# Delta rule on TensorE: position-indexed matrices on the opposite half of the partitions, and crossed and straight 64x64 products sent in turn

## What was changed

The products of TensorE fall in two kinds. "Crossed" ones read one half of the partitions and write the other: `AabT`, `AakT`, `AqbT`, `AqkT`, `Vt`, `RH`, `S` and `Y`. All others stay straight. With that every matrix whose rows are positions lies on the half opposite to its head, and those with rows of channels lie on the head's own half. The number and size of the products stay as they were, and so do the orders of VectorE and ScalarE.

`PE_GROUPS` joins some stages with `|`. The stages of a group first take all their waits, then `together` sends their products in turn, a pair of heads at a time, always from the stage with the fewest columns sent. Joined are `AabT|Z32|RH+`, `AakT|X32`, `D2|RH` and `D8|S` in every half, `Z64|Vt` for q = 0 and `U|Vt` for q = 1. In `Z64|Vt`, `U|Vt` and `D8|S` the order of the half stays as it was but for the mixing; `X32` and `AakT` share a place, and so do `AabT` and the two stages behind it.

```diff
@@ -1453,8 +1453,10 @@
 
 
 
-PE_HALF = [("AabT Z32 RH+ X32 AakT D2 RH AqbT Z64 Vt X64t D4 U w D8 S X4 Y+ Y AqkT centred ss squares").split(),
-           ("AabT Z32 RH+ X32 AakT D2 RH AqbT Z64 kinv X64t D4 U Vt D8 S X4 spread Y+ Y bonus AqkT g").split()]
+PE_GROUPS = [("AabT|Z32|RH+ AakT|X32 D2|RH AqbT Z64|Vt X64t D4 U w D8|S X4 Y+ Y AqkT centred ss squares").split(),
+             ("AabT|Z32|RH+ AakT|X32 D2|RH AqbT Z64 kinv X64t D4 U|Vt D8|S X4 spread Y+ Y bonus AqkT g").split()]
+PE_HALF = [[name for group in half for name in group.split("|")] for half in PE_GROUPS]
+CROSSED = ["AabT", "AakT", "AqbT", "AqkT", "Vt", "RH", "S", "Y"]
@@ -2191,18 +2193,31 @@
                         tu, qu, user = USES[before]
                         wait_made(qu, tu, LAST_OUT.get(user, user))
 
-                def product(out, terms, opens=True, closes=True):
+                def product(out, terms, crossed, done, opens=True, closes=True):
+
 
                     alone = opens and closes and len(terms) == 1
                     for n, (l, r) in enumerate(terms):
                         for j in range(HP):
-                            for h in HALF:
+                            for i, h in enumerate(HALF):
                                 by = masks[h, ID] if r is None else r[h, j]
-                                last = pe.matmul(out[h, j, :], l[h, j], by, start=alone or (opens and n == 0 and j == 0),
+                                last = pe.matmul(out[HALF[1 - i] if crossed else h, j, :], l[h, j], by, start=alone or (opens and n == 0 and j == 0),
                                                  stop=alone or (closes and n == len(terms) - 1 and j == HP - 1))
-                    if not closes:
-                        last.then_inc(opened, 1)
-                    return last
+                            if n == len(terms) - 1 and j == HP - 1:
+                                last.then_inc(done, 1)
+                            yield out.shape[2]
+
+                def together(*products):
+
+
+                    sent = [next(x) for x in products]
+                    while products:
+                        i = sent.index(min(sent))
+                        n = next(products[i], None)
+                        if n is None:
+                            products, sent = products[:i] + products[i + 1:], sent[:i] + sent[i + 1:]
+                        else:
+                            sent[i] += n
 
                 def intra(q, t, stage):
                     m = M[q]
...
                     wait_bank_free(t, q, stage)
-                    b = result(t, q, stage)
                     if stage == "AabT":
                         wait_hats("a", "b")
-                        last = product(b, [(m["bT"], I_aT(m))])
+                        term = m["bT"], I_aT(m)
                     elif stage == "AqbT":
                         wait_hats("b")
                         wait_for(hats_pool[q], full_turns(t))
-                        last = product(b, [(m["bT"], m["rT"])])
+                        term = m["bT"], m["rT"]
...
                     elif stage == "X64t":
                         wait_made(q, t, "Z64", "Xt32")
-                        last = product(b, [(m["Z64"], m["Xt"])])
-                    last.then_inc(mm[q], 1)
+                        term = m["Z64"], m["Xt"]
+                    yield 0
+                    yield from product(result(t, q, stage), [term], stage in CROSSED, mm[q])
 
                 turns = {"opened": 0}
 
-                def open_bank(b, term):
-
-                    turns["opened"] += 1
-                    product(b, [term], closes=False)
-
                 def with_state(q, t, stage):
 
                     m = M[q]
-                    b = result(t, q, stage.rstrip("+"))
-                    if stage in ("RH+", "Y+", "U", "S"):
+                    opens, closes = stage not in OPENED, not stage.endswith("+")
+                    if opens:
                         wait_bank_free(t, q, stage.rstrip("+"))
+                    else:
+                        wait_for(opened, turns["opened"])
                     if stage == "RH+":
                         wait_made(q, t, "AakT", "Vt")
-                        open_bank(b, (m["AakT"], m["Vt"]))
-                        return
-                    if stage == "Y+":
-                        open_bank(b, (state_in(t, q), m["rT"]))
-                        return
-                    if stage in OPENED:
-                        wait_for(opened, turns["opened"])
-                    if stage == "RH":
+                        terms = [(m["AakT"], m["Vt"])]
+                    elif stage == "Y+":
+                        terms = [(state_in(t, q), m["rT"])]
+                    elif stage == "RH":
                         if is_samples(t):
                             wait_for(smp_in, 16)
                         elif q == 1:
                             wait_for(dve_out[0], at(t, DVE_OUT[0], "S"))
                         elif not is_first(t):
                             wait_for(dve_out[1], at(t - 1, DVE_OUT[1], "S"))
-                        last = product(b, [(aT(m), state_in(t, q))], opens=False)
+                        terms = [(aT(m), state_in(t, q))]
                     elif stage == "U":
                         wait_made(q, t, "X64t", "RH")
-                        last = product(b, [(m["Xt"], m["RH"])])
+                        terms = [(m["Xt"], m["RH"])]
                     elif stage == "S":
                         wait_made(q, t, "Bt", "Kt", "U")
-                        last = product(b, [(m["Bt"], m["U"]), (m["Kt"], m["Vt"])])
+                        terms = [(m["Bt"], m["U"]), (m["Kt"], m["Vt"])]
                     else:
                         wait_made(q, t, "AqbT", "AqkT", "U")
-                        last = product(b, [(m["U"], m["AqbT"]), (m["Vt"], m["AqkT"])], opens=False)
-                    last.then_inc(mm[q], 1)
+                        terms = [(m["U"], m["AqbT"]), (m["Vt"], m["AqkT"])]
+                    if not closes:
+                        turns["opened"] += 1
+                    yield 0
+                    yield from product(result(t, q, stage.rstrip("+")), terms, stage in CROSSED, mm[q] if closes else opened, opens, closes)
 
                 def finish(t, part):
                     W = width(t)
@@ -2339,19 +2350,21 @@
                 def half(t, q):
 
                     tb, qb = chunk_before(t, q)
-                    for step in PE_HALF[q]:
-                        if not runs(step, t, q):
+                    def of_ring(step):
+                        if step.rstrip("+") in WITH_STATE:
+                            return with_state(qb, tb, step)
+                        return intra(qb, tb, step) if step in MERGE else intra(q, t, step)
+
+                    for group in PE_GROUPS[q]:
+                        steps = [s for s in group.split("|") if runs(s, t, q)]
+                        if not steps:
                             continue
-                        if step.rstrip("+") in WITH_STATE:
-                            with_state(qb, tb, step)
-                        elif step in MERGE:
-                            intra(qb, tb, step)
-                        elif step in INTRA:
-                            intra(q, t, step)
-                        elif step in FINISH:
-                            finish(t - 1, FINISH.index(step))
+                        if steps[0].rstrip("+") in WITH_STATE + MERGE + INTRA:
+                            together(*[of_ring(s) for s in steps])
+                        elif group in FINISH:
+                            finish(t - 1, FINISH.index(group))
                         else:
-                            prepare(t + 1, step)
+                            prepare(t + 1, group)
 
                 prepare(FIRST, "w", "ss", "kinv")
                 schedule(half)
```

More of the change, by code:

```diff
@@ L2224, in intra @@
                         wait_for(hats_pool[q], full_turns(t))
-                        last = product(b, [(m["bT"], m["rT"])])
+                        term = m["bT"], m["rT"]
                     elif stage == "AakT":
                         wait_hats("a", "k")
-                        last = product(b, [(m["kT"], I_aT(m))])
+                        term = m["kT"], I_aT(m)
                     elif stage == "AqkT":
@@ L2231, in intra @@
                         wait_for(hats_pool[q], full_turns(t))
-                        last = product(b, [(m["kT"], m["rT"])])
+                        term = m["kT"], m["rT"]
                     elif stage == "Vt":
                         wait_z(pe, t)
-                        last = product(b, [(chunk_of(t, zv(t, 8, 4), q), None)])
+                        term = chunk_of(t, zv(t, 8, 4), q), None
                     elif stage == "D2":
                         wait_made(q, t, "Dt", "D")
-                        last = product(b, [(m["Dt"], m["Dp"])])
+                        term = m["Dt"], m["Dp"]
                     elif stage == "D4":
```

(16 more changed lines are left out.)

## What the kernel has to compute

```python
def step(S, inp):
    r_t, w_t, k_t, v_t, kk_t, a_t = inp
    sa = jnp.einsum('bhvk,bhk->bhv', S, -kk_t)
    S = (S * w_t[:, :, None, :] + sa[..., None] * (kk_t * a_t)[:, :, None, :]
         + v_t[..., None] * k_t[:, :, None, :])
    return S, jnp.einsum('bhvk,bhk->bhv', S, r_t)
...
s_last, y = lax.scan(step, s0, (tm(r4), tm(w4), tm(k4), tm(v4), tm(kk), tm(a4)))
```

## The kernel as it stood

| what | value |
|---|---|
| time, median of 2 runs | 1208.27 us (1199.83 to 1216.71) |
| the profiled execution's own time | 1202.8 us |
| its span on the slowest core | 1200.9 us |
| PE, DVE, ACT, POOL busy over the span | 89%, 65%, 46%, 30% |
| 600 to 700 us (delta rule) | PE 90.63, DVE 69.48, ACT 57.94, POOL 29.76 us busy; granted clock 1.00 |
| 640.14 to 653.45 us (half turn, q = 0) | 13.31 us: PE 12.06, DVE 8.89, ACT 9.03 busy |
| 653.45 to 667.00 us (most of the half turn, q = 1) | 13.55 us: PE 12.46, DVE 10.07, ACT 5.74 busy |

### One profiled run, no edit

One profiled execution on the slowest core, in us unless ns is written; L12 is line 12 of the kernel. 1 busy time (PEld: TensorE's weight loads), 2 busy tenths in 40 slices (PEclk: granted clock), 3 DMA queues, 4 the chain that ended last, 5 costly groups with the idle time before them and its releaser, 6 DMA issues. The chain is left out here.

```text
span 1200.9 us, 33742 instructions; the slowest of 8 cores (1188.6 to 1200.9 us)
## 1 busy us (share of the span) xinstructions
PE 1071.8 (89%) x14354; PEld 1027.4 (86%) x14354; DVE 778.9 (65%) x1544; ACT 547.0 (46%) x1121; POOL 362.3 (30%) x524
## 2 busy tenths in 40 slices
PE   6899799999998376998989999899987999999996
PEld 6799799999987266888888888888886999999996
DVE  5677777945548824675676676766564678886553
ACT  5243233235533145555665556655442554444352
POOL 0002598800965003222232222342223023331000
PEclk9899899999988687999999999999999999999998
DMA  7625552555532610112200100111000645556631
GB/s 210 207 72 119 141 175 87 126 144 148 121 95 71 153 47 2 33 54 71 70 23 22 41 25 24 34 33 34 18 3 11 228 141 181 189 175 193 193 110 37
DMA packets 124966, 115.84 MB, mean 96 GB/s; under 512 B 30464, under 2 KB 111488, under 8 KB 124800
## 3 DMA queue, kind: packets, MB, share of 16 engines
q1 hardware_dynamic: 124816, 113.68, 33.4%
HBM read 95.77 MB, written 16.71 MB: 94 GB/s over the span
## 5 line engine op out<-in xcount | busy, mean ns | idle before, releaser
L1015 PE MATMUL in_pp<-in_x_hi,in_w_hi 128*128 128x416 f32 (+1 forms) x352 | 133.2, 379 | 29.5 <-DVE in_w_lo L815 29.5
L1016 PE MATMUL in_pp<-in_x_lo,in_w_hi 128*128 128x416 f32 (+1 forms) x352 | 126.9, 361 | 0.0
L1017 PE MATMUL in_pp<-in_x_hi,in_w_lo 128*128 128x416 f32 (+1 forms) x352 | 126.7, 360 | 0.0
L2201 PE MATMUL rw_ring<-rw_XD,rw_Dpt 64*64 64x128 f32 (+1 forms) x1584 | 94.6, 257 | 20.6 <-DVE rw_XD L1922 18.3
L2062 ACT COPY rw_XD<-rw_ring 128x256 f32<-128x256 f32 x132 | 48.8, 369 | 124.5 <-PE rw_ring L2201 121.0
L2201 PEld LDWEIGHTS rw_ring<-rw_XD,rw_Dpt 64*64 64x64 f32 x1584 | 75.9, 134 | 29.3 <-DVE rw_XD L1922 16.3
L1015 PEld LDWEIGHTS in_pp<-in_x_hi,in_w_hi 128*128 128x128 f32 x352 | 69.6, 198 | 34.2 <-DVE in_w_lo L815 22.0
L1894 DVE STREAM_TRANSPOSE rw_Dpt<-rw_XD 128x256 f32<-128x256 f32 x99 | 43.8, 443 | 78.0 <-ACT rw_XD L2062 78.0
L742 ACT ACTIVATE home_zo<-in_zrow,in_rest 128x416 f32<-128x416 f32 (+1 forms) x50 | 31.8, 636 | 136.5 <-issue 76.8
L815 DVE TENSOR_TENSOR in_w_lo<-home_raw,in_w_hi 128x1024 fp32r<-128x1024 f32 x38 | 61.4, 1615 | 48.8 <-ACT in_w_hi L709 48.3
L1376 PE MATMUL tail_bank<-tail_xn_hi,tail_w_hi 128*128 128x264 f32 (+1 forms) x272 | 79.0, 290 | 0.1
(11 more groups left out here) (442 smaller groups left out, 3196.8 us busy)
## 6 DMA issues: line engine op xcount, KB each, us to landing
home_raw<-in_w_in SPq DMA_DIRECT2D x38, 512.0 KB, 4.9
early_raw<-in_w_gate SPq DMA_DIRECT2D x15, 512.0 KB, 3.4
early_raw<-in_w_val SPq DMA_DIRECT2D x15, 512.0 KB, 3.3
scratch_zr<-home_zo SPq DMA_DIRECT2D x36, 208.0 KB, 2.6
home_raw<-in_w_down SPq DMA_DIRECT2D x8, 512.0 KB, 4.2
early_raw<-in_w_down SPq DMA_DIRECT2D x8, 512.0 KB, 4.5
home_raw<-scratch_zr SPq DMA_DIRECT2D x7, 576.0 KB, 5.1
home_raw<-in_w_gate SPq DMA_DIRECT2D x7, 512.0 KB, 3.4
```

What stands on the lines that cost most here:

```text
L1015: pe.matmul(out, wh[:, k, :], of_slot(xh, x, k), start=(k == 0), stop=False)
L1016: pe.matmul(out, wh[:, k, :], of_slot(xl, x, k), start=False, stop=False)
L1017: mm = pe.matmul(out, wl[:, k, :], of_slot(xh, x, k), start=False, stop=(k == KD - 1))
L2201: last = pe.matmul(out[h, j, :], l[h, j], by, start=alone or (opens and n == 0 and j == 0), stop=alone or (closes and n == len(terms) - 1 ...
```

## Timing with the edit

New time over old: 1.011, so slower.

The changed kernel takes 1213.73 us (median of 11 runs, 1209.37 to 1249.17) against 1201.46 us for the kernel before (10 runs). The ratio, in which disturbed runs are left out, is 1.011, with a 95% interval from 1.0079 to 1.0141: 1.1% slower, where a small gain was forecast. The profiled execution took 1217.31 us.

What follows compares the result with a forecast made beforehand. TensorE seemed to bound the delta rule, though not everywhere, as its chain waits for VectorE. Of 90 us hidden little counted after AabT's delay: 0 to 10 us gain, most likely about 3, so 1205 us, range 1172 to 1240 us.

Steps and rivals of the forecast that it cites:

- The two heads of a stage already run side by side, and crossed and straight products run beside each other too: TensorE: products on different halves start 0.01 us apart; crossed and straight ones were expected to use different array quarters and overlap.
- Of 2.7 us hidden per half turn little counts: Delta rule: groups hide 2.7 us of TensorE's time per half turn, 90 us over 33 if all counted; little does.
- at full clock the change is worth 0 to 0.3 us per half turn: Delta rule: expected net gain of 0 to 0.3 us per half turn, 0 to 10 us in all, most likely about 3.
- Hiding S behind D8 gains nothing, since X4 waits for VectorE: From D8 to X4 2.35 us pass, 1.09 us of matmul, then copy, transpose and add; hiding S there gains nothing.
- AabT's wait for the add of X4 and its sharing with RH+ eat the gain: Start of a half turn: AabT waits 0.64 us past its old start, its last product 0.46 us more, delaying VectorE 1.1 us.
- at most 1.8 us: Per half turn: the most that hiding Z32, X32, RH and Vt could win, set against VectorE starting 1.1 us late.
- The sum ended there: Whole delta rule: hidden work less AabT's delay gave 0 to 10 us gain, most likely about 3, with no further term.
- The way to a slower time was that the four quarters do not run together, 1238 us: AabT, RH+ and Z32 still take 1.8 us, D8 up to 0.9 us later; slower by over 2% had chance 0.23.
- the reciprocal in q = 1: Half turns with q = 1: only 0.46 us is lost behind q = 0, but this reciprocal holds what is won.

## Afterwards

### Why the prediction was wrong

The forecast was a gain of 0 to 10 us, 3 most likely. The kernel became 1.1% slower (ratio 1.011), about 12 us.

The measured outcome is the sum of three things. The crossed placement by itself gains 15.9 us: with all stages placed so and none joined, the kernel took 1185.56 us. Joining AabT with Z32 and RH+ gives 11.6 us of that back: with this one group added it took 1197.11 us. Joining the others as well makes the changed kernel, 1213.73 us, and of these last 16.6 us about 15 are the clock: TensorE's busy share from 600 to 800 us fell from 90% to 74%, and a core spent 42 us at the lower of the two granted levels in the delta rule, 2 us before. When idle time of the changed kernel was filled with 12 wide products per turn that nobody reads, the clock came back and the time fell to 1198.53 us.

The low stretches came with the other groups and not with AabT's: with all of them joined but AabT sent alone the kernel took 1204.18 us and had 35 us low; with AabT's group alone joined it had 6 us.

Point by point:

- *The two heads of a stage already run side by side, and crossed and straight products run beside each other too.* Right. D8 and both terms of S together take 1.17 us, D8 alone 1.09 us. With the same groups and no stage crossed, the kernel took 1257.23 us, and two half turns (25.10 us before the change) 28.33 us instead of 25.18 us. The Trainium skill, TensorEngine Tiling (Array Packing), Key Properties, states that tiles operate independently. The 1.17 us agree with it, between tiles that share their input rows as well.
- *Of 2.7 us hidden per half turn little counts; at full clock the change is worth 0 to 0.3 us per half turn.* Right in size for the whole stage, though by luck in part. The half turns between the first and the last chunk, taken where no low stretch touched them or the one before, add up to 426.6 us, 429.8 us before: a gain of 3.2 us, within the forecast 0 to 10 us. But the steady half turns gain nothing (25.18 us for two at full clock, 25.10 us before); the gain sits in the last seven intervals, where `Y`, `AqbT` and `AqkT` are sent as well (112.4 us, 116.7 us before), and the forecast had no term for them.
- *Hiding S behind D8 gains nothing, since X4 waits for VectorE.* Right: 2.35 us from D8 to X4, before and after, with TensorE idle 1.19 us instead of 0.33 us.
- *AabT's wait for the add of X4 and its sharing with RH+ eat the gain.* Right in direction, with the sizes too high. That group alone costs 0.94 us per two half turns (24.20 to 25.14 us), where 1.1 and 0.46 us had been put down. What hiding won without that group was 0.90 us per two half turns with nothing joined (25.10 to 24.20 us) and 0.67 us with all joined but AabT (24.43 us), where at most 1.8 us had been allowed for each half turn. How much of the 0.94 us is the wait and how much the sharing was not separated.
- *The sum ended there.* This is the step that failed. It took the idle time that hiding leaves on TensorE as free. The mean core took 15 us more than the half turns add up to at full clock, 2 us before, which turns the gain of 3.2 us at full clock into a loss. The page of before has its lowest slice of the clock, 0.6, just where TensorE was least busy, but no term of the sum asked what the clock would do once TensorE idled more in the delta rule.
- *The way to a slower time was that the four quarters do not run together, 1238 us.* That rival was refuted by the 1.17 us above; the slower time came by another way. In the changed kernel the granted clock from 600 to 800 us was 0.93 at a busy share of 73 to 74%; with the wide unread products it was 1.00 at 79 to 80%. The Trainium skill, TensorE: Matmul & The Clock Gate, Part 1, states that a gate at half rate or full rate follows how busy TensorE has recently been. This agrees with the 0.5 and 1.0 of the stage in the traces, and with the run in which unread products brought the clock back. The busy share of the profile is not a full measure of it, though: with the same groups and nothing crossed TensorE was busy for 82%, and a core still spent 20 us low, while with all crossed and nothing joined it was busy for 80 to 81% and spent 9 us low.

The forecast also took the two halves of the change as one. It credited the joined sending with the overlap. But a crossed stage that follows a straight one overlaps with it by plain program order: in the kernel with nothing joined S started 0.50 us after D8 and ran among its last products, where it had started 0.92 us after it before the change. Joining adds a common wait and a later end for its first member, and little overlap that was not there already.

Open is which property of the joined kernels lowers the clock, beyond that filling their idle time restores it, and why the lower stretches come where they do: cores of one execution, with the same program, had between 31 and 51 us of them. Not tried were the other groups one by one, nor the role of the reciprocal in q = 1, which the forecast named.

### What to carry to other kernels

Place small products on different quarters of the array first, and time that alone; neighbours in program order then overlap, and nothing has to wait for a partner. Join two stages only if both are ready at the same time and nobody waits for the first; here neither AabT's group nor the others together gained anything over the placement alone. When a change takes work off TensorE in a stage whose chain runs over other engines, read the granted clock of that stage after it: here it fell from 1.00 to 0.93, and that cost as much as the placement had gained.

### What the runs showed of the hardware that was not expected

Products on different quarters overlapped across stages without being interleaved by the program, where the later stage waited for nothing: S started 0.50 us behind D8 instead of 0.92 us.

Extra products on TensorE, put where it was mostly idle, were not always free. Two fillings with 64 and 56 extra narrow products a turn made the half turns 11.5 and 9.7 us longer in sum at full clock (438.1 and 436.3 against 426.6 us), with 6.7 and 9.3 us of waits that the profile puts down to nothing. With 12 wide products a turn, which kept TensorE as busy (79 to 80% in 600 to 800 us), the sum did not grow (426.1 us), and such waits were 1.9 us, 2.0 us without any filling. That the number of instructions is the reason was not shown: the narrow ones also stood in places where TensorE had not been idle.
